# Order of loads, products and transposes in the first norm stage, and of the late modulation products in the routing stage

## What was changed

In the routing stage of layer 0, SyncE's queue loads all 8 late pieces without the two small transfers of the prompt picks between them; GpSimd issues those two transfers (in both layers). TensorE and ScalarE do the first 4 late pieces ahead of the transposes of the gathered prompt rows, and the other 4 behind them. Those transposes go to PSUM banks 0 to 3 in place of 4 to 7, and the wait for their copies stands later. In the first norm stage the first four tiles of x are loaded ahead of all four pieces (before: two pieces, four tiles, two pieces). The transposes of their upper halves come after the first piece in place of the third, and those of the lower halves go by column block, the first three blocks without a wait for the last piece's columns. ScalarE does all four pieces between the squares of tiles 3 and 4, and GpSimd the bias and scale ahead of tile 4 in place of 7.

```diff
@@ stage_norm, SyncE
                 if l == 0:
-                    for n in range(2):
-                        load_piece(K, sp, n)
                     for t in range(4):
                         load_x(t)
-                    for n in range(2, ADA_FIRST):
+                    for n in range(ADA_FIRST):
                         load_piece(K, sp, n)
@@ GpSimd
-                    if l == 0 and t == 7:
+                    if l == 0 and t == 4:
                         ada_pool(K, pool, s, ada, 0, [(0, 0)], None)
@@ ScalarE
-                    for i in range(2):
-                        ada_scalar(K, act, s, ada, i, K.w_used, i + 1)
                 for t in range(NT):
-                    if l == 0 and t in (4, 7):
-                        i = 2 if t == 4 else 3
-                        ada_scalar(K, act, s, ada, i, K.w_used, i + 1)
-                        if i == 3:
-                            ada_columns(K, act, s, ada, i)
+                    if l == 0 and t == 4:
+                        for i in range(ADA_FIRST):
+                            ada_scalar(K, act, s, ada, i, K.w_used, i + 1)
+                    if l == 0 and t == 5:
+                        ada_columns(K, act, s, ada, ADA_FIRST - 1)
@@ TensorE
-                        if i == 2:
+                        if i == 0:
                             for t in range(4):
                                 pe.wait_ge(s["scaled"], t + 1)
...
                     ada_turn(K, pe, s, ada, ADA_FIRST - 1)
-                    pe.wait_ge(s["ada_cols"], ADA_FIRST)
-                for t in range(4):
+                    for k in range(4):
+                        pe.wait_ge(s["ada_cols"], ADA_FIRST if k == 3 else ADA_FIRST - 1)
+                        for t in range(4):
+                            mm = pe.transpose(K.ps[:, k * PIECE + t * P:k * PIECE + (t + 1) * P], xt[:, t, k * P:(k + 1) * P], K.c("ident"))
+                    mm.then_inc(s["turned"], 4)
+                for t in range(4 if l else 0):
                     pe.wait_ge(s["scaled"], t + 1)
-                    for k in range(KT if l else 4):
+                    for k in range(KT):
@@ stage_route
-        TURN = 4 * PIECE
+        TURN = 0
+        EARLY = 4
@@ TensorE
+                if late:
+                    for i in range(EARLY):
+                        piece(i)
                 for g in range(GROUPS):
                     pe.wait_ge(s[f"xp_in{g}"], 16)
...
                 if late:
-                    pe.wait_ge(s["xp_out"], GROUPS)
-                    for i in range(ADA_LATE):
-                        pe.wait_ge(s[f"late{i % 2}"], 16 * (i // 2 + 1))
-                        ada_tensor(K, pe, s, ada, i, wl[:, i % 2], s["ada_product"])
-                        if i == 4:
+                    for i in range(EARLY, ADA_LATE):
+                        piece(i)
+                        if i == EARLY + 1:
+                            pe.wait_ge(s["xp_out"], GROUPS)
                             ada_gate_turn(K, pe, s, ada, 1)
                     ada_turn(K, pe, s, ada, ADA_LATE - 1)
+                pe.wait_ge(s["xp_out"], GROUPS)
                 pe.wait_ge(s["picked"], 1)
@@ SyncE
-                if late:
-                    for i in range(2):
-                        load_late(i)
-                with nc.allow_non_contiguous_dma("a few words"):
-                    sp.wait_ge(s["p_picked"], 1)
-                    sp.dma_start(K.picks.rearrange("k (e c) -> e k c", e=E), sent[:]).then_inc(s["p_stored"], 16)
-                    sp.wait_ge(s["p_stored"], 16)
-                    sp.dma_start(came[:], K.picks.rearrange("k (g p) -> p k g", p=P)).then_inc(s["p_in"], 16)
                 if late:
-                    for i in range(2, ADA_LATE):
-                        load_late(i)
+                    for i in range(ADA_LATE):
+                        if i >= 2:
+                            sp.wait_ge(s["ada_product"], i - 1)
+                        sp.dma_start(wl[:, i % 2], K.late_pieces[i]).then_inc(s[f"late{i % 2}"], 16)
@@ GpSimd
+                with nc.allow_non_contiguous_dma("a few words"):
+                    pool.wait_ge(s["p_picked"], 1)
+                    pool.dma_start(K.picks.rearrange("k (e c) -> e k c", e=E), sent[:]).then_inc(s["p_stored"], 16)
+                    pool.wait_ge(s["p_stored"], 16)
+                    pool.dma_start(came[:], K.picks.rearrange("k (g p) -> p k g", p=P)).then_inc(s["p_in"], 16)
                 pool.wait_ge(s["p_in"], 16)
@@ ScalarE: the first 4 pieces ahead of the scaling of the prompt rows, the others behind it
```

More of the change, by code:

```diff
@@ L1786, in _, with piece @@
                 mm.then_inc(s["affT"], 1)
+                def piece(i):
+                    pe.wait_ge(s[f"late{i % 2}"], 16 * (i // 2 + 1))
+                    ada_tensor(K, pe, s, ada, i, wl[:, i % 2], s["ada_product"])
+                if late:
+                    for i in range(EARLY):
+                        piece(i)
                 for g in range(GROUPS):
@@ L1847, in _, with rows @@
                 act.wait_ge(s["logits"], 1)
+                def rows(i):
+                    ada_scalar(K, act, s, ada, i, s["ada_product"], i + 1)
+                    if i == EARLY + 2:
+                        ada_gate_copy(K, act, s, ada)
+                if late:
+                    for i in range(EARLY):
+                        rows(i)
                 for g in range(GROUPS):
```

## The program it belongs to

```python
def adaln(cond, w, b):                       # w: 1024 x 6144 per layer
    return jnp.split(jax.nn.silu(cond) @ w + b, 6, axis=-1)

for l in range(2):
    sh1, sc1, gt1, sh2, sc2, gt2 = adaln(cond, w_ada[l], b_ada[l])
    h = modulate(rms_norm(x, g_norm[l, 0]), sh1, sc1)
    x = x + gt1 * mixer(h)
    h = modulate(rms_norm(x, g_norm[l, 1]), sh2, sc2)
    x = x + gt2 * expert_choice_moe(h, ...)

def expert_choice_moe(h, w_router, w_gate, w_up, w_down):
    aff = softmax(h @ w_router)              # 16 experts
    gate, idx = top_k(swapaxes(aff, 1, 2), cap)   # 128 sample, 16 prompt tokens per expert
    xin = h[bidx, idx]
    ...
```

## Baseline

| what | value |
|---|---|
| time, median of 3 runs | 4253.79 us (4247.06 to 4260.75) |
| profiled execution: its own time / its span | 4251.47 us / 4249.8 us |
| mean granted TensorE clock, share of full | 0.913 |
| TensorE matmul busy | 3599.3 us, 85% |
| VectorE, ScalarE, GpSimd busy | 28%, 25%, 8% |
| moved from and to HBM | 677.27 MB, mean 159 GB/s |

### Profiler output for the unedited kernel

How to read it: one execution, slowest core, us unless ns; L and a number is a source line. 1 busy time by engine, 2 the same in 40 slices (tenths; PEclk the granted TensorE clock), 3 DMA queues, 4 the chain that set the end, 5 groups by cost and what they waited for, 6 DMA issues and landing times. The chain is left out here.

```text
span 4249.8 us, 59167 instructions
## 1 busy us (share of the span) xinstructions
PE 3599.3 (85%) x23306; PEld 3231.2 (76%) x23306; DVE 1206.5 (28%) x1965; ACT 1067.6 (25%) x2267; POOL 323.9 (8%) x476
## 2 busy tenths in 40 slices
PE   6999666745868999999979999677779589999996
PEld 4988566544436999999969998566664289999995
DVE  3111555556251000000031111477752510000001
ACT  3111455444121111121131111354431111111112
POOL 1000243100000000000010000000000000000001
PEclk9999877867977999999989999888889799999998
DMA  7221100441446788788822211111104268877875
GB/s 261 86 87 67 46 18 24 153 147 44 159 170 229 269 274 283 257 282 287 279 95 86 86 67 48 64 56 55 60 21 174 98 212 288 282 257 267 288 270 178
DMA packets 324983, 677.27 MB, mean 159 GB/s; under 512 B 20033, under 2 KB 43234, under 8 KB 324826
## 3 DMA queue, kind: packets, MB, share of 16 engines
q1 hardware_dynamic: 297406, 581.45, 37.8%
q0 software_dynamic: 24960, 93.10, 8.0%
q10 hardware_dynamic: 2496, 1.03, 0.1%
HBM read 592.29 MB, written 83.76 MB: 159 GB/s over the span
## 5 line engine op out<-in xcount | busy, mean ns | idle before, releaser
L2056 PE MATMUL ps<-moe_xT,weights 128*128 128x144 f32 x8192 | 1019.3, 287 | 7.0 <-DVE moe_acc L2176 3.7
L2056 PEld LDWEIGHTS ps<-moe_xT,weights 128*128 128x128 f32 x8192 | 1012.6, 191 | 9.4 <-issue 5.3
L2080 PE MATMUL ps<-moe_hid,weights 128*128 128x144 f32 x4096 | 510.3, 287 | 1.4 <-DVE moe_hid L2163 1.4
L2080 PEld LDWEIGHTS ps<-moe_hid,weights 128*128 128x128 f32 x4096 | 503.4, 190 | 4.4 <-DVE moe_hid L2163 1.9
L2163 DVE TENSOR_TENSOR moe_hid<-moe_silu,ps 128x144 f32<-128x144 f32 x256 | 78.0, 305 | 1374.7 <-ACT moe_silu L2127 1374.7
L2127 ACT ACTIVATE moe_silu<-ps 128x144 f32<-128x144 f32 x256 | 74.6, 291 | 931.4 <-PE ps L2056 931.4
L1683 PE MATMUL ps<-weights,hT 128*128 128x512 f32 x576 | 264.2, 620 | 20.6 <-DVE out_tmp L1710 16.3
L670 PE MATMUL ps<-in_c_h_hi,in_c_w_hi 128*128 (+1 forms) x768 | 261.4, 340 | 13.0 <-DVE weights_lo L641 11.2
L670 PE MATMUL ps<-hT_lo,in_c_w_hi 128*128 (+1 forms) x768 | 259.7, 338 | 0.0
L670 PE MATMUL ps<-in_c_h_hi,weights_lo 128*128 (+1 forms) x768 | 257.5, 335 | 0.0
L1683 PEld LDWEIGHTS ps<-weights,hT 128*128 128x128 f32 x576 | 113.4, 199 | 162.6 <-issue 139.9
(11 more groups left out here) (446 smaller groups left out, 5158.8 us busy)
## 6 DMA issues: line engine op xcount, KB each, us to landing
weights<-in_w_gate_e SPq DMA_DIRECT2D x64, 2048.0 KB, 9.0
weights<-in_w_up_e SPq DMA_DIRECT2D x64, 2048.0 KB, 13.9
weights<-in_w_down_e SPq DMA_DIRECT2D x64, 2048.0 KB, 10.0
weights<-in_w_ada SPq DMA_DIRECT2D x16, 2048.0 KB, 17.1
weights<-in_w_in_c SPq DMA_DIRECT2D x10, 2048.0 KB, 8.6
feature_rows<-in_c_stage SPq DMA_DIRECT2D x96, 192.0 KB, 1.9
route_late<-in_w_ada SPq DMA_DIRECT2D x8, 2048.0 KB, 8.8
weights<-in_w_in_ab SPq DMA_DIRECT2D x7, 2048.0 KB, 20.3
```

Source lines behind the costliest of these rows:

```text
L2056: mm = pe.matmul(K.ps[:, a:a + CAP], K.W[:, slot, k, col:col + P], xT[:, k, :], start=(k == 0), stop=(k == KT - 1))
L2080: mm = pe.matmul(K.ps[:, DN[dt % 2]:DN[dt % 2] + CAP], K.W[:, slot, k, col:col + P], hid[:, k, :], start=(k == 0), stop=(k == KT - 1))
```

## Timing with the edit

About level: a run takes 0.43% less time than it did.

The kernel takes 4235.82 us (median of 6 runs, 4232.69 to 4243.48) against 4254.19 us before (6 runs). The ratio is 0.9957 with a 95% interval of 0.9946 to 0.9967, a gain of 18.4 us. The profiled execution took 4236.66 us, with a span of 4235.0 us. TensorE's mean granted clock is 0.915, and the busy sums are nearly those of before.

What follows compares the result with a forecast made beforehand. The late pieces were taken to bound layer 0's routing stage: last piece at about 1287 plus 7.0 us makes 1294 against 1312.73, a gain of about 19 us, so 4235 us, range 4225 to 4247.

Steps and rivals of the forecast that it cites:

- The late pieces bound the routing stage, not the search: Layer 0's routing stage: TensorE's late pieces set the end, VectorE idling 31.30 us; starting them earlier gains about 19 us.
- The chain by which the stage would end: Layer 0's routing stage: pieces start about 1243, 1249, 1255, 1261, the last about 1287; VectorE resumes at 1294 against 1312.73.
- The tail from the last piece to VectorE's copy: End of layer 0's routing stage: VectorE resumes 7.0 us after the last piece begins.
- The prompt rows' transposes: Layer 0's routing stage, TensorE between fourth and fifth late piece: these transposes add 2.5 us of delay.
- The search was to end 13 us ahead: Layer 0's routing stage: VectorE's search ends some 13 us before the stage's end, so the pieces still bound it.
- The small transfers would crawl behind the streaming pieces: Routing stage, strongest way to no gain: TensorE waits some 20 us, first stage loses 3 us, 4257 us; no separate chance.
- In layer 1 the picks have slack: Layer 1's routing stage: the picks there have slack; no size given.
- The first stage gains nothing: First norm stage: nothing expected; same bytes ahead of the last piece, 3.43 us of transposes no longer awaited, but offsetting losses.
- the faster clock: First norm stage, TensorE's last piece: it loses the faster clock that followed the transposes (1.92 us for its product).
- ScalarE's squares would come later: First norm stage: ScalarE's later squares are pushed back; no size given.

## Afterwards

### Why the prediction was right, and which step of it was not

The prediction was 4235 us, and 4235.82 was measured. Its main step, that the order of the late modulation products sets the end of the routing stage, held; its reason for a first stage that gains nothing did not hold.

*The late pieces bound the routing stage, not the search.* Shown. Before, VectorE had its picks and then waited 31.3 us for TensorE, which started the eight pieces only behind the prompt rows. With four pieces done while those rows were on their way the stage fell from 84.1 to 65.8 us, and the kernel from 4254.2 to 4235.8. With everything else of the change kept and only the eight pieces put behind the prompt rows again, the stage took 83.1 us and the kernel 4252.1: this order is the main cause. The routing change by itself gave a ratio of 0.9959, against 0.9957 for the whole.

*The chain by which the stage would end.* After the first issue the prediction had the first four pieces at 14, 20, 26 and 32 us and the last at 58; they came at 15.7, 22.6, 28.3, 34.4 and 60.1. The first was late by 1.4 us and the second by 2.3, and some 2 us of delay ran through to the last. The tail from the last piece to VectorE's copy was taken as 7.0 us and was 5.7, as the last turns ran faster; in the other three runs with the new order it lay between 4.1 and 6.4, and with the old order put back it was 7.6. So the stage's 65.8 us against the forecast 65 hold two errors of opposite sign, and that the sum came out so close was luck in part. By the measured times the earlier start gave 20.4 us (15.7 in place of 36.1), the eight pieces with the prompt rows between them took back 3.5, and the tail gave 1.3: 18.2 in all. The prompt rows' transposes were put at 2.5 us of delay; the step from the fourth piece to the fifth took 8.9 us in place of 5.9, which is 3.0. The search was to end 13 us ahead of the picks' turning, and VectorE sat idle for 13.1.

*The small transfers would crawl behind the streaming pieces.* This was the way to lose the gain, and half of it happened. Issued by GpSimd beside the streaming pieces, the second transfer of the picks took 5.9 us from issue to its reader; with the eight products put back behind the prompt rows, and so no piece on its way at that moment, it took 2.8 from the same queue. But the prompt rows still came before TensorE was through its four pieces, so nothing waited. The Trainium skill, "DMA: Bandwidth & Descriptors", section "SWDGE vs HWDGE vs iDMA", says that the transfers that GpSimd issues and those of SyncE go to different queues inside each DMA engine, served in turn. The traces here show little gained by it: the store of the picks, issued while pieces were loading, took 5.1 to 6.2 us from GpSimd, and 5.2 to 6.5 from SyncE in the pieces' own queue. With the transfers back on SyncE the last piece began 2.4 us later and the stage took 66.6 us in place of 65.8, so little of the gain hangs on their move.

*In layer 1 the picks have slack.* This held. There too the transfers went to GpSimd, and TensorE came to the prompt rows 13.9 us after it began to turn the affinities that are searched, in place of 12.3. It then still waited 22.0 us for VectorE's search (24.2 before), and turned the picks 40.9 us after the affinities both times.

*The first stage gains nothing.* The outcome held: with its change alone the kernel took 4253.4 us, a ratio of 1.0003. The reason failed. The prediction said that TensorE would lose the faster clock at the last piece and that ScalarE's squares would come later. In the whole change's trace the clock was not lost: that product took 1.93 us, the last square came at 41.7 us (41.8 before), and TensorE ended the stage at 52.8 us in place of 56.4. With the first stage's change alone both things happened: the product took 3.64 us, the last square came at 44.3, and TensorE ended at 57.1. The next stage began at 60.4 to 60.9 us in all three. What held it is SyncE, which is part of the barrier and was issuing six 2 MB pieces until 59.3 to 59.9 us; the next stage began 1.0 us after that each time. When four of the six were issued in the next stage instead, that stage began at 54.7 us and its first product on the projection's weights came 5.8 us earlier. The kernel's time, 4231.96 us, could not be told from 4235.82. The prediction never looked at what SyncE did at the barrier, so its right outcome for this stage was luck.

### What to carry to other kernels

Where loaded buffers stand full while the engine in front of them waits for a longer chain, put the independent products ahead of that chain; the gain is the earlier start of the round of load, product and reload, and can be summed from the rows. Before costing a rearranged stage, ask which engine reaches its barrier last, the one that issues loads for the next stage among them: here 3.6 us less of TensorE's work in the first stage moved nothing. Read gains from the stage itself, as the start of the routing stage lay up to 9 us apart between executions, with the stages ahead of it unchanged or shown to gain nothing.

### What the runs showed of the hardware

Issuing a load was not free while the DMA engines were busy: SyncE spent 31.9 us on the issue of six 2 MB pieces with these engines busy throughout (share 1.02, 369 GB/s), against 1.1 us for two such pieces at the very start of the kernel before. With that it held a barrier of all engines; with two of the six issued there the barrier opened 6.1 us earlier.

A small transfer was stretched by the pieces loading beside it: the 3 KB of the picks took 5.9 us from GpSimd with a piece on its way and 2.8 us with none.

The same product of 16 matmuls took 1.93 us in one trace and 3.64 in another at the same place in the first stage, with the same instructions ahead of it, so the granted level at a lone product between waits is not something to build a sum on.
